# Merging equal experts on VectorE alone, with a new division of GpSimd's writes over the stages

### What is the reference?

```python
def peer_rows(xr, wq, k1, k2, u_tab, v_tab):
    q = (xr @ wq).reshape(L, PEER_HEADS, D_KEY)
    s1 = jnp.einsum('lhk,hnk->lhn', q[..., :HALF_KEY], k1)
    s2 = jnp.einsum('lhk,hnk->lhn', q[..., HALF_KEY:], k2)
    v1, i1 = lax.top_k(s1, PEER_TOPK)          # 16 of 128
    v2, i2 = lax.top_k(s2, PEER_TOPK)
    cand = (v1[..., :, None] + v2[..., None, :]).reshape(L, PEER_HEADS, 256)
    best, flat = lax.top_k(cand, PEER_TOPK)
    expert = row * N_KEYS + col                # row, col: i1, i2 at flat // 16, flat % 16
    gate = jax.nn.softmax(best, axis=-1)       # 8 heads x 16 slots a token
    act = jax.nn.gelu(jnp.einsum('lhkd,ld->lhk', u_tab[expert], xr))
    return jnp.einsum('lhk,lhkd->ld', gate * act, v_tab[expert])
```

### What does the change do?

Equal experts are found and summed by VectorE alone (compare, multiply with the gates, reduce), one token tile at a time between the routing of tiles; ScalarE has no part in it. Routing holds 80 first-layer tiles, so 46 are left for the stage after it. GpSimd issues 220 writes in routing instead of 208, 384 by the end of the first-layer stage instead of 560, and so 384 in the first value pass instead of 208. In the first-layer stage 104 units are used instead of 140, in the first value pass 40, and the remaining 144 in the first 108 steps of the second. In the first-layer stage the weighted adds come one step sooner, behind the next split. The order of the first 384 writes is a little different.

```diff
-EARLY_RETRIEVE, EARLY_ROUTE = 2, 72
+EARLY_RETRIEVE, EARLY_ROUTE = 2, 80
...
-MERGE_FROM, BLEND_STEP = 9, 4
-SCATTER_FROM, SCATTER_STEP = 20, 4
-HIDDEN_SCATTERS = 560
-HIDDEN_UNITS = 140
+EXP_AT = (3, 7, 18, 29, 40, 51, 62, 73, 77)
+SCATTER_FROM, ROUTE_SCATTERS = 20, 220
+HIDDEN_SCATTERS = 384
+HIDDEN_UNITS, FIRST_PASS_UNITS = 104, 40
...
-        first.sort(key=lambda ih: (ih[1] + 2 * ih[0], ih[0]))
+        first.sort(key=lambda ih: (ih[1] + 3 * ih[0], ih[0]))
...
-        exps = [4 + 5 * i for i in range(TILES)]
+        exps = [EXP_AT[i] for i in range(TILES)]
+        route_scatters = [0] * SCATTER_FROM + spread_evenly(ROUTE_SCATTERS, EARLY_ROUTE - SCATTER_FROM)
...
-            def squares(act, q):
...
-            def sums(act, q):
...
-            def blend(dve, q):
...
-                    for q in merges[j]:
-                        if q < merged_end:
-                            squares(act, q)
-                        if q >= 1:
-                            sums(act, q - 1)
...
-                    if j >= SCATTER_FROM:
-                        scatter.issue(pool, SCATTER_STEP)
+                    scatter.issue(pool, route_scatters[j])
...
+                def merge(i):
+
+                    wide = [P, CHUNK_SLOTS, HK]
+                    for c in range(0, CHUNKS_OF, 2):
+                        pair = [(u, slice((c + u) * CHUNK_SLOTS, (c + u + 1) * CHUNK_SLOTS)) for u in range(2)]
+                        if i or c:
+                            dve.wait_ge(routes.merged_ready, CHUNKS_OF * i + c)
+                        for u, slots in pair:
+                            last = nc.vector.tensor_tensor(same[:, u], expert[:, i].unsqueeze(1).to_broadcast(wide),
+                                                           expert[:, i, slots].unsqueeze(2).to_broadcast(wide), ALU.is_equal)
+                        link(last)
+                        for u, slots in pair:
+                            last = nc.vector.tensor_tensor(same[:, u], same[:, u], routes.gate[:, i].unsqueeze(1).to_broadcast(wide), ALU.mult)
+                        link(last)
+                        for u, slots in pair:
+                            nc.vector.tensor_reduce(routes.merged[:, i, slots], same[:, u], AX.X, ALU.add).then_inc(routes.merged_ready, 1)
...
                 for i, at in enumerate(ROUTE_ORDER):
                     tile(i, at)
...
+                    if 1 <= i <= DENSE_TILES:
+                        merge(i - 1)
...
                 for j in range(LATE):
-                    if j >= 2:
-                        sparse.add(dve, uses[j - 2])
                     if j + 1 < LATE:
                         make.split_low(nc.vector, dve, j + 1)
+                    if j >= 1:
+                        sparse.add(dve, uses[j - 1])
                     sparse.dot(dve, uses[j])
...
-        used = spread_evenly(left, STEPS - 20) + [0] * 20
+        used = spread_evenly(FIRST_PASS_UNITS, KEYS) + spread_evenly(left - FIRST_PASS_UNITS, KEYS - 20) + [0] * 20
```

More of the change, by code:

```diff
@@ L1609, in routing_phase @@
         same = sb("same", [P, 2, CHUNK_SLOTS, HK])
-        squared, blended, merged_end = sem("squared"), sem("blended"), CHUNKS_OF * DENSE_TILES
         shifted = sb("shifted", [P, PEER_HEADS, TOPK])
@@ L1668, in _ @@
                 early.split_high(act, 1)
-                merges = [[] for _ in range(EARLY_ROUTE)]
-                for q in range(merged_end + 1):
-                    merges[MERGE_FROM + q * (EARLY_ROUTE - MERGE_FROM) // (merged_end + 1)].append(q)
                 for j in range(EARLY_ROUTE):
@@ L1761, in tile @@
                     held(dve, routes.routed, i + 1, passed)
+                def merge(i):
[13 more added lines that the diff above has]
+                            nc.vector.tensor_reduce(routes.merged[:, i, slots], same[:, u], AX.X, ALU.add).then_inc(routes.merged_ready, 1)
                 dve.wait_ge(ids_landed, 16)
-                blended_to = 0
                 for i, at in enumerate(ROUTE_ORDER):
                     tile(i, at)
[L1767 to L1772, removed]
+                    if 1 <= i <= DENSE_TILES:
+                        merge(i - 1)
 def hidden_phase(nc, t, x_hi, x_lo, sparse, scatter, uses):
```

### Where does the old version spend its time?

One profiled execution on the slowest core, in us unless ns is written; L12 is line 12 of the kernel. 1 busy time (PEld: TensorE's weight loads), 2 busy tenths in 40 slices (PEclk: granted clock), 3 DMA queues, 4 the chain that ended last, 5 costly groups with the idle time before them and its releaser, 6 DMA issues. The chain is left out here.

```text
span 4085.9 us, 49425 instructions
## 1 busy us (share of the span) xinstructions
PE 3421.8 (84%) x16719; PEld 2942.9 (72%) x16719; DVE 2347.9 (57%) x4549; ACT 1613.9 (39%) x4554; POOL 1592.9 (39%) x1194
## 2 busy tenths in 40 slices
PE   5998798999898966767887667666659999999998
PEld 4997544447798966767887666666648888887887
DVE  3415443444588565564114454555448888898985
ACT  3322243433222576677882111111124444444443
POOL 1000200000000316556775777777757777421210
PEclk9999688889899988888998888888879999999999
DMA  2122391003111322222226666667679999999994
GB/s 78 46 84 101 132 405 38 1 5 115 51 40 49 104 67 66 67 64 82 82 86 248 235 249 252 242 255 253 238 273 390 389 386 371 366 394 394 400 350 162
DMA packets 258837, 777.68 MB, mean 190 GB/s; under 512 B 51872, under 2 KB 153376, under 8 KB 216128
## 3 DMA queue, kind: packets, MB, share of 16 engines
q1 hardware_dynamic: 186240, 415.74, 28.9%
q0 software_dynamic: 70656, 352.78, 22.6%
q10 hardware_dynamic: 1728, 6.49, 0.4%
HBM read 658.87 MB, written 115.56 MB: 190 GB/s over the span
## 5 line engine op out<-in xcount | busy, mean ns | idle before, releaser
L1506 POOL DMA_INDIRECT scratch_gates<-routes_merged,routes_at x768 | 963.8, 1255 | 275.3 <-issue 224.7
L1992 PE MATMUL val_acc<-n_hi 128*128 128x512 f32 x1536 | 599.7, 390 | 62.0 <-DVE n_lo L2027 61.0
L1993 PE MATMUL val_acc<-n_lo,n_hi 128*128 128x512 f32 x1536 | 599.0, 390 | 0.0
L1994 PE MATMUL val_acc<-n_hi,n_lo 128*128 128x512 f32 x1536 | 598.9, 390 | 0.0
L122 PE MATMUL route_hidden<-n_hi,route_u_hi 128*128 128x384 f32 x1152 | 412.3, 358 | 202.7 <-ACT route_hidden_out L1453 166.4
L1564 DVE CUSTOM_DVE_ANT_0 sparse_rows<-sparse_rows,mixed 128x1024 f32<-128x1024 f32 x288 | 351.6, 1221 | 375.0 <-DMA sparse_rows<-in_uv_rows,routes_at 340.4
L122 PE MATMUL hid_hidden<-n_hi,hid_u_hi 128*128 128x384 f32 x864 | 334.9, 388 | 251.7 <-DVE hid_u_lo L1457 251.7
L1553 POOL DMA_INDIRECT sparse_rows<-in_uv_rows,routes_at x256 | 357.6, 1397 | 458.8 <-DVE mixed L1587 388.6
L1964 ACT ACTIVATE n_hi<-val_v_raw 128x1024 fp32r<-128x1024 f32 x256 | 270.8, 1058 | 480.5 <-PE val_acc L1994 419.9
L123 PE MATMUL route_hidden<-n_lo,route_u_hi 128*128 128x384 f32 x1152 | 408.6, 355 | 0.0
L124 PE MATMUL route_hidden<-n_hi,route_u_lo 128*128 128x384 f32 x1152 | 407.2, 353 | 0.0
(11 more groups left out here) (289 smaller groups left out, 6689.3 us busy)
## 6 DMA issues: line engine op xcount, KB each, us to landing
val_v_raw<-in_v_rows SPq DMA_DIRECT2D x256, 512.0 KB, 6.8
scratch_gates<-zeros POOLq DMA_DIRECT2D x32, 1536.0 KB, 57.5
val_gate<-scratch_gates SPq DMA_DIRECT2D x256, 192.0 KB, 7.2
val_coef<-scratch_hidden SPq DMA_DIRECT2D x256, 192.0 KB, 7.6
route_u_raw<-in_peer_u SPq DMA_DIRECT2D x72, 512.0 KB, 3.7
scratch_hidden<-route_hidden_out SPq DMA_DIRECT2D x144, 192.0 KB, 1.9
hid_u_raw<-in_peer_u SPq DMA_DIRECT2D x54, 512.0 KB, 5.5
scratch_hidden<-hid_hidden_out SPq DMA_DIRECT2D x108, 192.0 KB
```

The lines of the kernel that those rows point to most:

```text
L1506: pool.indirect_dma_start(self.t["gates"].rearrange("c r (l o) -> (c r l) o", o=1), bass.IndirectOffsetOnAxis(ap=self.routes.at[:, i, slot ...
L1992: nc.tensor.matmul(out, c_hi[:, s, tok], v_hi[:, s, to], start=(j == 0), stop=False)
L1993: nc.tensor.matmul(out, c_hi[:, s, tok], v_lo[:, s, to], start=False, stop=False)
L1994: last = nc.tensor.matmul(out, c_lo[:, s, tok], v_hi[:, s, to], start=False, stop=(j == KEYS - 1))
```

### How long did it take before?

| what | before |
|---|---|
| median of 3 runs | 4092.79 us (4085.72 to 4093.1) |
| profiled execution, its own time | 4087.66 us |
| its span | 4085.9 us |
| TensorE, VectorE, ScalarE, GpSimd busy | 84%, 57%, 39%, 39% |
| routing, from the first split | 1304 to 2172 us |
| indirect write: mean of one, idle "issue" before all 768 | 1255 ns, 224.7 us |
| indirect gather: mean of one | 1397 ns |
| dot product and weighted add of a unit: mean of one | 1221 and 1280 ns |
| loads of a value step | 512, 192 and 192 KB |

### What did the forecast say?

The prediction took TensorE to bound routing, GpSimd and TensorE the first-layer stage, GpSimd the first pass and DMA most of the second; 4087 minus 455 plus 315 gave 3947 us, between 3820 and 4075.

### Faster or slower?

New time over old: 0.9615, so faster.

The changed kernel takes 3934.75 us (median of 4 runs, 3931.88 to 3935.8) against 4092.94 us before, a ratio of 0.9615 with a 95% interval of 0.9598 to 0.9631. The profiled execution has a span of 3930.1 us, 155.8 us less.

A forecast was written before the change was run, and what follows sets the result against it.

The forecast's parts named there:

- Routing: Routing of first-layer tiles: without the merges 80 tiles at about 9.6 us make 770 us, instead of 868 for 72.
- close behind: In routing: GpSimd's splits, writes and issue take 8.2 us a step, little less than TensorE's tile.
- VectorE's load: In routing: nine token tiles at about 34 us and six merges at less than 60 make 680 to 710 us.
- First-layer stage: Stage after routing: GpSimd's items, some 415 us, against 46 TensorE tiles, 428; expected 460 us, from 792.
- Gap: Pause between first-layer stage and value stage: GpSimd's backlog, shrinking from 46 to 20 us.
- First pass: First value pass: 384 writes and 40 gathers at 1.5 us, 640 us of GpSimd against 531, plus 110.
- Second pass: Second value pass: 108 steps at 383 GB/s need some 640 us, then twenty at 4: 720 to 735, plus 205.
- The way to a slower result: Near 4170 us if busy VectorE stretches GpSimd's writes and splits: routing 800, first-layer stage 550, passes 700 and 760; slower 0.13.

### Why was the prediction right?

**Main cause.** ScalarE lost the merges, so TensorE no longer waits for its activations in routing. With the merges moved to VectorE and everything else as before but the places of ScalarE's exponentials, the kernel took 3956 us, 136 less than before, of the 158 us that the whole change gains; TensorE's wait for ScalarE fell from 166 us to 4. TensorE's matmuls there also took 634 us instead of 664, at a granted clock of 0.95 instead of 0.89. The rest is small against it. Eight tiles and twelve writes moved into routing, the earlier weighted add and the new order of the first writes bring 37 us more (3919 us with the old shares of writes and units), and the new shares give 15 back. The earlier add is worth some 45 us in the changed kernel (put back late: 3980 in a single run, against 3935); the eight tiles, the twelve writes and the order of the writes were not tried by themselves.

**Routing.** The prediction took a tile as 9.6 us once the merges were off ScalarE, 770 us for 80. It took 759, 9.5 a tile, so the gain came for the reason given. But two terms inside were off and cancelled, which is luck. TensorE was cheaper than forecast, 8.75 us a tile (700 busy at a granted clock of 0.96) for 9.3 read at 0.89. GpSimd, forecast at 8.2 us a step and "close behind", was the limit: with a split at 2.82 us and a write at 1.55 us busy it was busy or at issue for 540 of 552 us, 9.3 a step, and the 59 us that TensorE waited were all for its splits. VectorE's load was put at 680 to 710 us and was 695, also by two errors: a merge is 24 wide operations and not 48 (48 at the 2.3 us named would be 110 us, and not "less than 60"; it measured 60), and nine tiles at 34 us and six merges at 60 make only 666; a tile measured 37.

**First-layer stage.** Forecast 460 us, measured 461. The prediction counted 415 us of GpSimd's items and 428 of TensorE's tiles as about equal limits, and took 460 for the stage. The trace agrees: GpSimd 345 us busy and 73 at issue, 418, plus 44 of waits; TensorE 411 busy, 62 waiting for splits. Neither alone was shown to set the stage. With the new shares and the earlier add but the old routing, 54 tiles and 286 items (274 in the changed kernel) took 472 us; TensorE was then 461 us busy, GpSimd busy or at issue for 438. The 9.3 us a tile had been read from a stretch with a granted clock of 0.89; at 0.99 a tile took no more than 8.7.

**Gap.** The pause between the last first-layer tile and the value stage was taken as GpSimd's backlog, which fewer writes shorten: forecast 20 us, measured 42. This term failed. Writes left over from the stage ran for 16 us; then every engine stood for 10 us at the barrier between the stages, and 14 us went to the first loads of the value stage. The smaller share of writes does not touch these 24 us.

**First pass.** Forecast 640 us as GpSimd's 424 items at 1.5 us, measured 646, with GpSimd busy or at issue for 615 and 19 more in one wait for an add; TensorE stood 71 us before the second pass. Right.

**Second pass.** Forecast 720 to 735 us, measured 709. The term was taken at 383 GB/s, what the first pass before had moved; in two full stretches it moved 403 and 407 GB/s at a DMA share of 1.0:

```profile
3400.00:3600.00 200.00, 149.82 (x605) 114.09 (x604) 174.85 (x235) 66.42 (x156) 80.35 (x45) 0.95 1.01 403
3600.00:3800.00 200.00, 157.43 (x633) 119.80 (x632) 183.57 (x247) 69.20 (x164) 87.17 (x48) 0.97 1.02 407
```

VectorE was 87 and 92% busy in the same stretches, so it was close behind, as forecast. The mechanism is the one named, the size was 2 to 4% high.

**What the sum hid.** The forecast won 455 us ahead of the value stage and paid back 315, and the parts were 447 and 292. Read so, the new shares look like the engine of the gain. They are not: the changed kernel with the old shares of writes and units took 3919 us, no slower than with the new ones. They shorten the first-layer stage by 259 us and lengthen the two passes by 291. The writes go from one stage that GpSimd fills to another that it then fills, at about 1.5 us each with issue in both (688 us for 460 items, 615 for 414), and the units go to a pass in which the DMA is already full. The new shares with the earlier add but without the merges gained 30 us, less than the add alone is worth in the changed kernel.

**The way to a slower result** was named as a busy VectorE that stretches GpSimd's writes to 1.65 us and its splits to 3. In routing, where VectorE is busy, most of that came: writes at 1.55 us (1.31 before) and splits at 2.82 (2.43 before). The merges did it: with them moved alone the writes took 1.57. Routing still took 759 us and not 800. In the first pass, where VectorE had less to do than before, a write fell from 1.36 to 1.18 us, so the average over the kernel, 1.30 for 1.26, hides the effect.

### What carries over to other kernels?

An engine's busy time and idle time add up to every stage; what marks the engine that sets it is that it is busy, or waits for nobody, nearly all the time, while the others wait for it. Moving items of its list to another stage gains only where that engine has time to spare there: add up both ends before counting the gain. An average price over the whole kernel can hide a price that rose in the stage that matters. A change of several parts is best priced part by part. Here one part carried nearly everything, and the two parts with the most spectacular rows, minus 325 and plus 292 us, nearly cancelled.

### What did the runs show of the hardware?

GpSimd issues the same indirect write faster when VectorE rests. Two stretches of the changed kernel's first pass show it:

```profile
2600.00:2800.00 200.00, 200.00 (x885) 165.64 (x884) 141.64 (x192) 78.02 (x128) 159.59 (x133) 1.00 0.87 288
3128.00:3196.00 68.00, 5.11 (x23) 3.91 (x21) 0.00 (x0) 0.00 (x0) 51.21 (x53) 0.56 0.26 79
```

With VectorE at 71% an item took 1.20 us on average, with VectorE idle 0.97, both beside 0.3 us of issue. The two stretches also differ in DMA load and in TensorE's work, but shorter ones of the same pass separate this. VectorE pauses until 3005.1 us there and then runs; the write just before and the second one after are these:

```profile
3004.59 0.97 POOL L1506 DMA_INDIRECT scratch_gates<-routes_merged,routes_at  x1 [0.30 <-issue]
3007.45 1.31 POOL L1506 DMA_INDIRECT scratch_gates<-routes_merged,routes_at  x1 [0.31 <-issue]
```

The DMA share was higher in the pause (0.75 from 3002 to 3005 us) than behind it (0.62 from 3005.8 to 3014), and TensorE was busy in both. Of the 410 writes and gathers of the pass, all 151 that met no VectorE instruction took 0.96 to 1.00 us. But not every instruction slows them: 51 that met only VectorE's split of 1024 elements also took 0.97, and 9 that met only a dot product; the other 199 took 1.40 on average, up to 2.01. Why these differ stays open. It seems to go both ways: VectorE's multiply of 2048 elements took 2.43 us in routing before and 2.70 after, when GpSimd splits and writes more densely beside it. The Trainium skill, page GPSIMD Engine Reference, section Specifications, says that GpSimd's interfaces to SBUF are shared with VectorE and contended by VectorE instructions with two SBUF inputs. These rows agree in part: the multiply has two such inputs, but so has the split of 1024 elements, beside which the writes were not slower.

DMA in the second pass held about 405 GB/s while the DMA share stood at 1.0; the first pass before moved only 383 at the same share, so a full share is not one rate. The Trainium skill, page DMA: Bandwidth & Descriptors, section Measured (HBM→SBUF, 128 partitions, SWDGE, issued from GpSimd), gives 425 GB/s for 16 MB loads with the pair's other core idle; the mixed loads and gathers here stay a little below that.
